# An expert's last two down panels ahead of the next expert's third gate panel, and a program order of its own for the last expert

## The chip, the cores and the metric

The kernel runs on one core of a Trainium2 chip. The metric is the device time of one execution in microseconds (us). Engines: PE (TensorE) multiplies, DVE (VectorE) and ACT (ScalarE) do elementwise work, POOL (GpSimd) issues indirect transfers, SP (SyncE) issues the other transfers. They run side by side and wait for one another on semaphores.

## What is computed

A decoder block: a mixer (gated linear attention beside a short convolution), then a mixture of experts, then an RMS norm. The change lies in the experts and the last norm:

```python
def moe_ffn(h, w_router, b_router, w_gate_up, b_gate_up, w_down, b_down):
    # 1024 tokens, top 4 of 32 experts, D = F = 1024
    ...
    gu = lax.ragged_dot(xs, w_gate_up, group_sizes) + b_gate_up[e_sorted]
    gate, lin = jnp.split(gu, 2, axis=-1)
    gate = jnp.minimum(gate, SWIGLU_LIMIT)
    lin = jnp.clip(lin, -SWIGLU_LIMIT, SWIGLU_LIMIT)
    act = (lin + 1.0) * (gate * jax.nn.sigmoid(SWIGLU_ALPHA * gate))
    out = lax.ragged_dot(act, w_down, group_sizes) + b_down[e_sorted]
    ...
    y = jnp.einsum("tkd,tk->td", out_pairs, gates.astype(out.dtype))
return rms_norm(x, g_final)          # x already holds x + moe_ffn(...)
```

All is float32. A product is made of three: each operand is split into a rounded high part and a low rest, and high x high, low x high and high x low are added up.

## The kernel before, in words

The tokens of an expert stand in tiles of 128 rows; a tile may have up to 32 further rows, its *spill*. Here there are 32 tiles, one after the other: 31 passes of a loop (`body`) and a last one written out behind it. Below, *expert* means such a tile, t its number, "spill expert" one that has spill rows.

**Panels.** The weights of an expert come in 12 panels of 1 MB (m = 0 to 11): m = 0 to 3 give the gate and linear columns of half j = 0, m = 4 to 7 those of half j = 1, m = 8 to 11 are the down product; m = 8, 9 use the activations of half 0 and m = 10, 11 those of half 1. A panel is 12 matmuls of 512 columns on PE (`products`, L2695), preceded by two bias matmuls where m is 0, 4 or 8.

**Order.** The table `ORDER` (L80) says which panel stands at position p of pass t: panels 4 to 9 of expert t at positions 0 to 5, then panels 0 to 3 of expert t + 1 at 6 to 9, then panels 10 and 11 of expert t at 10 and 11. All four engines walk the same positions. `TAIL` (L81) names the positions of the last expert.

**Splitting.** The split panels stand in four buffers (WS = 4). When PE has finished position p, ACT rounds the panel of position p + 4 into the buffer that came free (`split`, L2383, `m_w_hi`), and DVE then subtracts to get the low part (L2508, `m_w_lo`). PE starts position p + 4 when that low part is there (`wlo`).

**Activations.** When the gate columns of half j are done, ACT takes a sigmoid (L2394); DVE makes the activations in three instructions (`activate`, L2535, L2538, L2542); PE turns them with four transposes (`a_turn`, L2684: half 0 behind position 1, half 1 behind position 6); ACT rounds them (`a_split`, L2405, `m_a_hi`, both in position 2 and position 7); DVE subtracts the low part (L2560, `m_a_lo`, behind the instructions of positions 2 and 8). PE waits for this low part (semaphore `alo`) at position 4 for half 0 and at position 10 for half 1. On each engine instructions run strictly in the order written, so a late one holds up all behind it.

**Others.** A spill expert adds narrow matmuls on PE (`s_gate_up`, `s_down`: behind position 5 and behind position 11), and three short DVE instructions per half (`s_activate`, L2548 to L2555). `x_turn` (L2670) turns the next expert's tokens behind position 1. ACT writes the weighted result (`store`, L2418, behind position 11), and POOL adds it to the rows in memory (L2279, `y_rows`). After the last expert, SP reads all rows back (L2232), ACT makes sums of squares and roots (`root`, L2430 and L2432), DVE scales (`norm`, L2604), and the rows of the last expert itself are added on the core (L2625), normed (L2636) and sent by POOL (L2363).

Of the kernel before, what the change touches and what calls it, by code (L numbers as in the profile page):

```python
# [23 lines left out]
ALU = mybir.AluOpType  # L24
# [2076 lines left out]
def experts(nc, w_gate_up, w_down, h_rows, y_rows, slot_rows, cst, now, where, expert_f, b_split, raw, w_first, x_hi,  # L2101
# [15 lines left out]
    with ExitStack() as ctx:  # L2117
# [11 lines left out]
        gate_t, act_t = sb("gate_t", [P, NW]), sb("act_t", [P, 2, NW])  # L2129
# [8 lines left out]
        junk = half_slot(5, 0)  # L2138
        same_row = xs[:, 0:P // SPILL].rearrange("p k c -> p (k c)")
        stat, s_stat = xs[:, P // SPILL:P // SPILL + 3], xs[:, P // SPILL + 3]  # L2140
# [21 lines left out]
        def registers(eng, name="held"):  # L2162

            return [eng.alloc_register(f"{name}{i}") for i in range(7)]

        def about(eng, held, t):

            eng.load(held[0:4], now[0:1, bass.ds(t, 1), :])
            return [eng.snap(r, min_val=0, max_val=top) for r, top in zip(held, (1, MAX_SUPERS, 1, E - 1))]
# [6 lines left out]
        def spills_between(eng, held, t):  # L2176

            eng.load(held[6:7], where[0:1, bass.ds(t, 1), 3:4])
            return eng.snap(held[6], min_val=0, max_val=MAX_SUPERS)
# [10 lines left out]
        @block.sync  # L2190
        def _(sp):
            last = last_super(sp)
            held = registers(sp)

            def body(t, positions):
                hb, nb, _, e_next = about(sp, held, t)
                _, e = place_of(sp, held, t)
                for p in positions:
                    m, later = ORDER[p]
                    if m >= GU:  # L2200
                        sp.wait_ge(signals.s_dn, 4 * nb + (OPEN + m - (MP - 1)))
# [18 lines left out]
            sp.wait_ge(signals.wlo, count(last, 0))  # L2220
            sp.sem_inc(signals.waits_met, 1)
            sp.wait_ge(signals.s_gu, GU * nb + 5 * hb + OPEN)
            sp.sem_inc(signals.waits_met, 1)
            sp.dma_start(g[:, :], g_final.partition_broadcast(P)).then_inc(g_loaded, 16)
            for quarter in range(NG):
                sp.dma_start(g_quarter[SPILL * quarter:SPILL * (quarter + 1), :],
                             g_final[D // NG * quarter:D // NG * (quarter + 1)].partition_broadcast(SPILL)) \
                    .then_inc(g_loaded, 16)
            sp.wait_ge(signals.scattered, last + (OPEN + 1))
            sp.sem_inc(signals.waits_met, 1)  # L2230
            for i in range(TT):
                sp.dma_start(y_tile(i), y_rows[i * P:(i + 1) * P, :]).then_inc(y_loaded[i], 16)  # L2232
# [142 lines left out]
        def _(act):  # L2375
# [15 lines left out]
            def sigmoid(j, t):  # L2391
                act.wait_ge(signals.gate_done, 2 * t + (OPEN + j + 1))
                act.wait_ge(signals.activated, 2 * t + (OPEN + j))
                act.activation(gate_t[:, :], p_gate[j][:, :], ACT.Sigmoid, scale=ALPHA).then_inc(signals.sig, 1)  # L2394
# [18 lines left out]
            def store(t, hb, nb, hb_next, at):  # L2413
# [3 lines left out]
                for b in range(2):  # L2417
                    act.activation(y_out[:, b * NW:(b + 1) * NW], p_y[b][:, :], ACT.Copy,  # L2418
                                   scale=f32(slot_out[:, 0, 1:2])).then_inc(signals.y_stored, 1)
                with act.If(hb > 0):  # L2420
# [13 lines left out]

            def last_rows(hb, nb):
                act.wait_ge(signals.wlo, count(last, 1))
                act.sem_inc(signals.waits_met, 1)
                act.wait_ge(signals.s_gu, GU * nb + GU * hb + OPEN)
                act.sem_inc(signals.waits_met, 1)
                for i in range(TT):  # L2440
                    act.wait_ge(y_loaded[i], 16)
                    root(i, y_tile(i))
# [11 lines left out]
            def body(t, tail=False):  # L2454
                hb, nb, hb_next, _ = about(act, held, t)
                for p in range(MP):
# [4 lines left out]
                    if p in (2, 4) and not tail:  # L2461
                        act.wait_ge(signals.panel_done, count(t, p - 1))
                        x_split(p // 2 - 1, t + 1)
# [10 lines left out]
                    if p == 9 and not tail:  # L2474
                        sigmoid(0, t + 1)
                    if not tail:
                        act.wait_ge(signals.panel_done, count(t, p))
                        m, later = ORDER[(p + WS) % MP]
                        split(m, p + WS, t + (later + (p + WS) // MP))
                    elif p + WS < len(TAIL):  # L2480
                        act.wait_ge(signals.panel_done, count(t, p))
                        split(ORDER[TAIL[p + WS]][0], p + WS, t)
                if tail:
                    last_rows(hb, nb)
                else:
                    store(t, hb, nb, hb_next, count(t, MP - 1))
# [14 lines left out]
            body(last, tail=True)  # L2501

        @block.vector
        def _(dve):
# [27 lines left out]
            def activate(j, t, at):  # L2532

                dve.wait_ge(signals.sig, 2 * t + (OPEN + j + 1))
                dve.tensor_tensor(gate_t[:, :], p_gate[j][:, :], gate_t[:, :], ALU.mult).then_inc(signals.gated, 1)  # L2535
# [6 lines left out]
                dve.scalar_tensor_tensor(out=act_t[:, j], in0=gate_t[:, :], scalar=GATE_MAX,  # L2542
# [21 lines left out]
            def body(t, tail=False):  # L2564
                hb, nb, hb_next, _ = about(dve, held, t)
                for p in range(MP):
                    if p == 1:
                        dve.wait_ge(signals.panel_done, count(t, 4 - MP))
                        dve.wait_ge(signals.s_dn, 4 * nb + OPEN)
                        pick_expert(1, t, signals.picked_dn)  # L2570
                        s_activate(0, hb, nb)
                    if p == 2:
                        a_split(0, t)
                    if p == 3 and not tail:
# [3 lines left out]
                    if p == 4 and not tail:  # L2578
                        x_split(1, t + 1)
                    if p == 4:  # L2580
# [3 lines left out]
                    if p == 7 and not tail:  # L2584
# [5 lines left out]
                    if not tail:  # L2590
                        split(ORDER[(p + WS) % MP][0], p + WS, count(t, p + WS))
                    elif p + WS < len(TAIL):
                        split(ORDER[TAIL[p + WS]][0], p + WS, count(t, p + WS))
                if tail:
                    last_rows(t, hb, nb)
# [11 lines left out]
            def last_rows(t, hb, nb):  # L2607
# [8 lines left out]
                FIRST = 5  # L2616
# [42 lines left out]
            activate(0, 0, OPEN + 4)  # L2659
            with dve.Fori(0, last) as t:  # L2660
                body(t)
            body(last, tail=True)

        @block.tensor
        def _(pe):
# [95 lines left out]
            def body(t, tail=False):  # L2761
                hb, nb, hb_next, _ = about(pe, held, t)
                for p in range(MP):
# [27 lines left out]
                    if p == 4:  # L2791
                        s_turn(0, hb, nb)
                    if p == 5:
# [8 lines left out]
                    if p == 6:  # L2802
# [3 lines left out]
                        if not tail:  # L2806
                            pe.wait_ge(signals.spill_in, t + (OPEN + 1))
                            xs_turn(hb_next)
# [165 lines left out]
```

## Time and profile before

| | us |
|---|---|
| three runs: median (lowest to highest) | 2421.0 (2417.64 to 2421.53) |
| the profiled execution, first to last instruction (no other time of it is given) | 2425.3 |
| PE busy | 2362.7 (97%) |
| DVE busy | 1671.8 (69%) |
| ACT busy | 1273.2 (52%) |
| 16 DMA engines, queue of SP, share of the span | 61.2% |

Busy time says how much an engine did, not whether the rest waited for it: an engine at 69% may still be the one that PE waits for at one place in each pass. So what matters is where PE stands still, and what the engine that it waits for was doing just before. The experts take the part of the span from about 1094 us on.

### The profile page before, as it was taken

Reading aid. Unit: us, or ns where it says so; the run is one execution under the profiler, and the core shown is the slowest. Engines: PE = TensorE matmul, PEld = TensorE weight load, DVE = VectorE, ACT = ScalarE, POOL = GpSimd, SP = SyncE. Lnnn points to the kernel's source line nnn. Section 1 sums busy time; section 2 is a strip of 40 time slices with the busy share of each in tenths; the row PEclk is TensorE's granted clock in tenths of the full one; section 3 lists DMA queues with packets and bytes.
Section 4 is the critical chain, followed back from the end, with each engine's and each line's share of the span. In section 5 each row is a group of like instructions: output and inputs, shape, how many; then the busy total and the mean of one; then the engine's idle time right before and its main releaser. Section 6 shows DMA issues by size and latency. Waiting matters only on the chain.

```text
span 2425.3 us, 40227 instructions
## 1 busy us (share of the span) xinstructions
PE 2362.7 (97%) x13219; PEld 1877.2 (77%) x13316; DVE 1671.8 (69%) x1759; ACT 1273.2 (52%) x1352; POOL 386.6 (16%) x412
## 2 busy tenths in 40 slices
PE   9999999999999999979999999999999999999996
PEld 7887777888888887966788777777777887777775
DVE  5212546757766354367799887978877997788977
ACT  5314663322323121265677665767666776667766
POOL 0000000000000001462221212112212121212120
PEclk9999999999999999989999999999999999999998
DMA  5133234354434334448999898989889997989998
GB/s 128 35 48 53 69 92 104 79 70 75 81 72 177 111 138 134 149 166 295 323 377 380 314 329 283 383 304 380 302 292 331 386 379 268 343 311 377 343 342 301
DMA packets 264764, 553.25 MB, mean 228 GB/s; under 512 B 29449, under 2 KB 76297, under 8 KB 263570
## 3 DMA queue, kind: packets, MB, share of 16 engines
q1 hardware_dynamic: 241394, 497.22, 61.2%
q0 software_dynamic: 23296, 55.03, 8.1%
q8 instruction: 48, 0.79, 0.1%
q14 instruction: 26, 0.21, 0.0%
HBM read 501.18 MB, written 51.02 MB: 228 GB/s over the span
## 4 chain that ended last, share of the span: by engine, by line
PE 52%; DMA 1%; issue 1%; DVE 1%; ACT 0%; POOLq 0%; DVEq 0%; ACTq 0%
PE m_y L2700 5%; PE m_gate L2702 5%; PE m_gate L2700 5%; PE m_lin L2700 5%; PE m_lin L2702 5%; PE m_gate L2701 5%; PE m_lin L2701 5%; PE m_y L2702 5%; PE m_y L2701 5%; PE m_spill L2739 4%; PE m_spill L2751 2%; PE m_turn L2684 1%; PE m_lin L2708 1%; PE m_gate L2670 1%; PE m_lin L2670 1%
## 5 line engine op out<-in xcount | busy, mean ns | idle before, releaser
L2508 DVE TENSOR_TENSOR m_w_lo<-raw,m_w_hi 128x2048 fp32r<-128x2048 f32 x382 | 867.1, 2288 | 204.4 <-ACT m_w_hi L2383 202.2
L2383 ACT CAST m_w_hi<-raw 128x2048 fp32r<-128x2048 f32 x382 | 730.9, 1914 | 353.5 <-PE m_lin L2702 235.6
L121 PE MATMUL c_bank<-h_hi_r,ring_hi 128*128 128x512 f32 x656 | 259.0, 395 | 1.9 <-DVE qk_r L1427 0.9
L2700 PE MATMUL m_gate<-m_w_hi,x_hi 128*128 128x512 f32 x508 | 215.7, 425 | 0.0
L2700 PE MATMUL m_y<-m_w_hi,m_a_hi 128*128 128x512 f32 x512 | 211.0, 412 | 1.8 <-DVE m_a_lo L2560 1.8
L2702 PE MATMUL m_y<-m_w_hi,m_a_lo 128*128 128x512 f32 x512 | 200.5, 392 | 0.0
L2701 PE MATMUL m_y<-m_w_lo,m_a_hi 128*128 128x512 f32 x512 | 200.4, 391 | 0.0
L2702 PE MATMUL m_gate<-m_w_hi,x_lo 128*128 128x512 f32 x508 | 198.8, 391 | 0.0
L2700 PE MATMUL m_lin<-m_w_hi,x_hi 128*128 128x512 f32 x508 | 198.4, 390 | 0.0
L2702 PE MATMUL m_lin<-m_w_hi,x_lo 128*128 128x512 f32 x508 | 198.3, 390 | 0.0
L2701 PE MATMUL m_gate<-m_w_lo,x_hi 128*128 128x512 f32 x508 | 198.2, 390 | 0.0
L2701 PE MATMUL m_lin<-m_w_lo,x_hi 128*128 128x512 f32 x508 | 197.7, 389 | 0.0
L123 PE MATMUL c_bank<-h_lo_r,ring_hi 128*128 128x512 f32 x480 | 187.3, 390 | 0.0
L898 ACT CAST ring_hi<-ring_raw 128x512 fp32r<-128x512 f32 x126 | 78.5, 624 | 189.8 <-PE c_bank L124 140.9
L2279 POOL DMA_INDIRECT y_rows<-m_y_out,m_slot_out x31 | 83.7, 2699 | 514.4 <-ACT m_y_out L2418 269.4
L121 PEld LDWEIGHTS c_bank<-h_hi_r,ring_hi 128*128 128x128 f32 x656 | 123.1, 188 | 34.8 <-issue 7.1
L124 PE MATMUL c_bank<-h_hi_r,ring_raw_r 128*128 128x512 f32 x368 | 143.5, 390 | 0.0
L171 DVE TENSOR_TENSOR ring_raw_r<-ring_raw,ring_hi 128x2048 fp32r<-128x2048 f32 x25 | 57.6, 2303 | 109.8 <-ACT ring_hi L167 109.6
L167 ACT CAST ring_hi<-ring_raw 128x2048 fp32r<-128x2048 f32 x25 | 47.7, 1910 | 158.9 <-DMA ring_raw<-in_w_out 59.2
L1048 DVE TENSOR_TENSOR ring_hi<-ring_raw,ring_hi 128x512 fp32r<-128x512 f32 x126 | 86.8, 689 | 59.8 <-ACT ring_hi L898 59.8
L2700 PEld LDWEIGHTS m_y<-m_w_hi,m_a_hi 128*128 128x128 f32 x512 | 96.9, 189 | 29.7 <-issue 7.0
L2700 PEld LDWEIGHTS m_gate<-m_w_hi,x_hi 128*128 128x128 f32 x508 | 95.6, 188 | 23.0
(427 smaller groups left out, 4652.0 us busy)
## 6 DMA issues: line engine op xcount, KB each, us to landing
raw<-in_w_gate_up SPq DMA_DIRECT2D x512, 512.0 KB, 10.7
raw<-in_w_down SPq DMA_DIRECT2D x256, 512.0 KB, 14.6
ring_raw<-in_w_in SPq DMA_DIRECT2D x31, 1024.0 KB, 9.5
gates<-work POOLq DMA_DIRECT2D x32, 256.0 KB, 5.0
work<-gates SPq DMA_DIRECT2D x8, 1024.0 KB, 7.0
v<-in_x SPq DMA_DIRECT2D x8, 512.0 KB, 5.5
r_rows<-work POOLq DMA_DIRECT2D x16, 256.0 KB, 2.9
o_rows<-v SPq DMA_DIRECT2D x8, 512.0 KB
```

The source lines that it names most:

```text
L121: pe.matmul(out, left_hi(k), right_hi(k), start=first and k == kts[0], stop=False, skip_group_check=True)
L123: pe.matmul(out, left_hi(k), right_lo(k), start=False, stop=False, skip_group_check=True)
L124: mm = pe.matmul(out, left_lo(k), right_hi(k), start=False, stop=last and k == kts[-1], skip_group_check=True)
L898: act.copy(ring.form(m)[0], ring.block(n, *((0, 0), (0, 0), (1, 0), (1, 0), (0, 1), (1, 1), (0, 1))[f])) \
L1048: dve.tensor_tensor(lo, (a11, a11, a21, a21, a12, a22, a12)[f], f32(hi), ALU.subtract) \
L2279: pool.indirect_dma_start(out=y_rows[:, :], out_offset=bass.IndirectOffsetOnAxis(ap=slot_out[:, 0, 0:1], axis=0), in_=y_out[:, :], in_offs ...
L2383: act.copy(w_hi[:, p % WS].rearrange("p k b n -> p (k b n)"), raw[:, raw_slot(m)].rearrange("p k b n -> p (k b n)")).then_inc(signals.whi, 1)
L2508: dve.tensor_tensor(w_lo[:, p % WS].rearrange("p k b n -> p (k b n)"), raw[:, raw_slot(m)].rearrange("p k b n -> p (k b n)"), f32(w_hi[:, ...
L2700: pe.matmul(out, left_hi[:, kt], right_hi, start=False, stop=False, skip_group_check=True)
L2701: pe.matmul(out, left_hi[:, kt], right_lo, start=False, stop=False, skip_group_check=True)
L2702: mm = pe.matmul(out, left_lo[:, kt], right_hi, start=False, stop=kt == KT - 1, skip_group_check=True)
L2739: mm = pe.matmul(into(g), xs[:, 2 * (m % 4) + k], raw[:, raw_slot(m), k, :, P * g:P * g + P], start=False, stop=m % 4 == 3 and k == 1, ski ...
```

## The change

Panels 10 and 11 of expert t move from positions 10 and 11 to 8 and 9; panels 2 and 3 of expert t + 1 move from 8 and 9 to 10 and 11. With them move: PE's wait for the low part of half 1 (position 10 to 8), DVE's instruction that makes it (position 8 to 7, now directly behind the spill instructions), ACT's store (from behind position 11 to position 10), the sigmoid of the next expert's half 0 (position 9 to 11) and DVE's activation of it (position 10 to the start of the next pass). The last expert gets functions of its own: its half 1 is turned behind position 4 in place of 6, one of the eight roots is taken ahead of the rounding of half 1, and the first of the eight row tiles is read back earlier. Four registers more are bounded below at zero in each pass. The norm's statistics and its unused squares get places of their own or in the activations' tile.

```diff
-ORDER = [(m, 0) for m in range(4, 10)] + [(m, 1) for m in range(4)] + [(10, 0), (11, 0)]
-TAIL = (0, 1, 2, 3, 4, 5, 10, 11)
+ORDER = [(m, 0) for m in range(4, 10)] + [(0, 1), (1, 1), (10, 0), (11, 0), (2, 1), (3, 1)]
+TAIL = (0, 1, 2, 3, 4, 5, 8, 9)
+EARLY_ROOTS = 1
...
+            counted = [at_least_zero(eng, held[7 + i], held[i]) for i in range(3)] + [held[3]]
...
         @block.scalar
+            def last_body(t):
+                hb, nb, _, _ = about(act, held, t)
+                s_sigmoid(0, hb, nb)
+                for p in range(WS):
+                    if p == 2:
+                        a_split(0, t)
+                    if p == 3:
+                        sigmoid(1, t)
+                    act.wait_ge(signals.panel_done, count(t, p))
+                    split(ORDER[TAIL[p + WS]][0], p + WS, t)
+                as_copy(0, hb, nb)
...
+                for i in range(EARLY_ROOTS):
+                    tile_root(i)
+                a_split(1, t)
+                s_sigmoid(1, hb, nb)
+                as_copy(1, hb, nb)
+                last_rows(hb, nb)
...
-                    if p == 9 and not tail:
+                    if p == 10:
+                        store(t, count(t, 9))
+                    if p == 11:
                         sigmoid(0, t + 1)
...
         @block.vector
             def body(t):
                 hb, nb, hb_next, _ = about(dve, held, t)
+                activate(0, t, count(t, -1))
                 for p in range(MP):
...
                     if p == 7:
                         s_activate(1, hb, nb)
+                        a_split(1, t)
                         xs_copy(hb_next, nb + hb)
-                    if p == 8:
-                        a_split(1, t)
-                    if p == 10 and not tail:
-                        activate(0, t + 1, count(t, 9))
...
         @block.tensor
+                    if p == 8:
+                        pe.wait_ge(signals.alo, 2 * t + (OPEN + 2))
                     if p == 10:
-                        pe.wait_ge(signals.alo, 2 * t + (OPEN + 2))
                         s_turn(1, hb, nb)
...
+                    if p == 4 and tail:
+                        pe.wait_ge(signals.alo, 2 * t + (OPEN + 1))
+                        pe.wait_ge(signals.s_copied, 2 * nb + hb + OPEN)
+                        a_turn(1, t)
...
-                    if p == 6:
+                    if p == 6 and not tail:
```

What this makes of the program's order is shown at three places.

PE, where position 7 ends and position 8 begins. Before (`m_gate0` at position 8 is panel 2 of the next expert):

```order
L2700 MATMUL m_lin0<-m_w_hi,x_hi 128x512
L2701 MATMUL m_lin0<-m_w_lo,x_hi 128x512
L2702 MATMUL m_lin0<-m_w_hi,x_lo 128x512
L2769 REGISTER_ALU
L2700 MATMUL m_gate0<-m_w_hi,x_hi 128x512 [waits m_wlo]
```

and in the change (`m_y0` is panel 10):

```order
L2740 MATMUL m_lin0<-m_w_hi,x_hi 128x512
L2741 MATMUL m_lin0<-m_w_lo,x_hi 128x512
L2742 MATMUL m_lin0<-m_w_hi,x_lo 128x512
L2809 REGISTER_ALU
L2740 MATMUL m_y0<-m_w_hi,m_a_hi 128x512 [waits m_alo,m_wlo]
```

One panel behind the turning of half 1, PE now waits for DVE's low part of half 1 as well.

DVE, where that low part (`m_a_lo`) is made. Before, with the subtraction of position 11 ahead of it:

```order
L2546 UNCONDITIONAL_BRANCH
L2525 COMPARE_AND_BRANCH
L2526 ISA
L2527 REGISTER_ALU
L2528 COPY m_xs<-m_lin 128x256
L2525 UNCONDITIONAL_BRANCH
L2507 REGISTER_ALU
L2508 TENSOR_TENSOR m_w_lo<-raw,m_w_hi 128x2048
L2560 TENSOR_TENSOR m_a_lo<-m_turn,m_a_hi 128x512
```

and in the change, behind the subtraction of position 10 (the rows between the branches run for spill experts alone):

```order
L2538 REGISTER_ALU
L2539 TENSOR_TENSOR m_w_lo<-raw,m_w_hi 128x2048
L2577 COMPARE_AND_BRANCH
L2578 ISA
L2579 TENSOR_TENSOR m_gate_s<-m_spill,m_gate_s 128x128
L2581 REGISTER_ALU
L2582 TENSOR_SCALAR m_act_s<-m_spill 128x128
L2586 SCALAR_TENSOR_TENSOR m_act_s<-m_gate_s,m_act_s 128x128
L2577 UNCONDITIONAL_BRANCH
L2591 TENSOR_TENSOR m_a_lo<-m_turn,m_a_hi 128x512
```

It moved ahead by one 128x2048 subtraction; the one of position 10 still stands ahead of it.

DVE, at the start of a pass. Before:

```order
L2660 ISA
L2168 TENSOR_LOAD now
L2169 ISA
L2507 ISA
L2508 TENSOR_TENSOR m_w_lo<-raw,m_w_hi 128x2048
```

and in the change (`m_activations` holds the gate and the activations):

```order
L2700 ISA
L2175 TENSOR_LOAD now
L2170 ISA
L2565 ISA
L2566 TENSOR_TENSOR m_activations<-m_gate,m_activations 128x512
L2567 ISA
L2568 REGISTER_ALU
L2569 TENSOR_SCALAR m_activations<-m_lin 128x512
L2573 SCALAR_TENSOR_TENSOR m_activations<-m_activations 128x512
L2538 REGISTER_ALU
L2539 TENSOR_TENSOR m_w_lo<-raw,m_w_hi 128x2048
```

The activation of half 0 now runs behind all twelve subtractions of the pass before.

## Rows read from the trace of the kernel before

**Rows 1.** The page, part 1: busy us (share of the span) xinstructions

```profile
PE 2362.7 (97%) x13219; PEld 1877.2 (77%) x13316; DVE 1671.8 (69%) x1759; ACT 1273.2 (52%) x1352; POOL 386.6 (16%) x412
```

**Rows 2.** Waits of PE, 1125 to 2395 us: us in total, times, longest

```profile
PE m_lin L2708 <- issue: 6.2, 33, 0.3
```

**Rows 3.** Groups by line, 1120 to 2395 us

```profile
L2279 POOL DMA_INDIRECT y_rows<-m_y_out,m_slot_out x31 | 83.7, 2699 | 514.4 <-ACT m_y_out L2418 269.4 <-ACT m_ys_out L2424 223.2 <-issue 21.8
L2286 POOL DMA_INDIRECT y_rows<-m_ys_out,m_slot_out x13 | 20.8, 1597 | 4.0 <-issue 4.0
```

**Rows 4.** Timeline, no spill, positions 6 to 9: start, us, instruction, [idle before <-releaser]

```profile
2244.65 6.69 DVE L2508 TENSOR_TENSOR m_w_lo<-raw,m_w_hi 128x2048 fp32r<-128x2048 f32 x3
...
2246.44 0.60 PE L2684 MATMUL m_turn<-ident,m_act_t 128*128 128x128 f32 x4
2246.63 1.92 ACT L2383 CAST m_w_hi<-raw 128x2048 fp32r<-128x2048 f32 x1 [1.27 <-PE m_lin L2702]
...
2248.46 0.57 ACT L2405 CAST m_a_hi<-m_turn 128x512 fp32r<-128x512 f32 x1
...
2249.64 0.39 PE L2700 MATMUL m_gate<-m_w_hi,x_hi 128*128 128x512 f32 x1
...
2254.00 0.68 DVE L2560 TENSOR_TENSOR m_a_lo<-m_turn,m_a_hi 128x512 fp32r<-128x512 f32 x1
...
2254.60 2.28 DVE L2508 TENSOR_TENSOR m_w_lo<-raw,m_w_hi 128x2048 fp32r<-128x2048 f32 x1
```

**Rows 5.** Timeline of DVE in a spill expert

```profile
2332.58 0.28 DVE L2548 TENSOR_TENSOR m_gate_s<-m_spill,m_gate_s 128x128 f32<-128x128 f32 x1
...
2333.58 2.29 DVE L2508 TENSOR_TENSOR m_w_lo<-raw,m_w_hi 128x2048 fp32r<-128x2048 f32 x1
```

**Rows 6.** Timeline where one pass ends and the next begins, no spill

```profile
2223.40 0.68 DVE L2535 TENSOR_TENSOR m_gate_t<-m_gate,m_gate_t 128x512 f32<-128x512 f32 x1
...
2224.78 0.69 DVE L2542 SCALAR_TENSOR_TENSOR m_act_t<-m_gate_t,m_act_t 128x512 f32<-128x512 f32 x1
2224.85 1.91 ACT L2383 CAST m_w_hi<-raw 128x2048 fp32r<-128x2048 f32 x1 [0.80 <-PE m_y L2702]
...
2225.39 4.49 DVE L2508 TENSOR_TENSOR m_w_lo<-raw,m_w_hi 128x2048 fp32r<-128x2048 f32 x2
...
2230.55 0.60 PE L2684 MATMUL m_turn<-ident,m_act_t 128*128 128x128 f32 x4
```

**Rows 7.** The chain that ended last: start us, us, what (one such row a pass)

```profile
1907.51 0.44 PE m_gate L2670 x4
...
1943.52 0.44 PE m_gate L2670 x4
...
2019.60 0.44 PE m_gate L2670 x4
...
2067.21 0.44 PE m_gate L2670 x4
```

**Rows 8.** Timeline of PE, the last expert's last two panels

```profile
2398.99 0.66 PE L2684 MATMUL m_turn<-ident,m_act_t 128*128 128x128 f32 x4 [0.43 <-DVE m_act_t L2542]
2401.42 0.50 PE L2700 MATMUL m_y<-m_w_hi,m_a_hi 128*128 128x512 f32 x1 [1.77 <-DVE m_a_lo L2560]
...
2402.94 0.63 PE L2700 MATMUL m_y<-m_w_hi,m_a_hi 128*128 128x512 f32 x1
...
2408.41 0.39 PE L2702 MATMUL m_y<-m_w_hi,m_a_lo 128*128 128x512 f32 x1
```

**Rows 9.** Stretches: A:B us, PE busy (x), granted PE clock, DMA share, GB/s

```profile
2402.86:2406.27 3.41, 3.41 (x9) 0.50 1.03 411
...
1052.00:1055.40 3.40, 2.15 (x19) 1.00 0.70 275
```

**Rows 10.** Timeline of PE, a shorter wait in the routing part

```profile
1053.26 0.95 PE L1968 MATMUL g_p_low<-g_xT,g_wr 128*32 128x128 f32 x7 [1.25 <-ACT g_xT L1728]
```

**Rows 11.** Timelines of ACT and DVE behind the last expert

```profile
2401.36 1.28 ACT L2432 ACT_TABLE_LOAD   x1
...
2410.03 1.41 DVE L2625 SCALAR_TENSOR_TENSOR m_y_out<-m_y,m_slot_out,xg 128x512 f32<-128x512 f32 x2
...
2415.72 1.28 DVE L2636 SCALAR_TENSOR_TENSOR m_y_out<-m_y_out,m_xs,raw 128x1024 f32<-128x1024 f32 x1
```

More of the change, by code:

```diff
@@ L2162, in registers, with at_least_zero @@
         def registers(eng, name="held"):
-            return [eng.alloc_register(f"{name}{i}") for i in range(7)]
+            return [eng.alloc_register(f"{name}{i}") for i in range(11)]
+        def at_least_zero(eng, bounded, loaded):
+            eng.reg_alu(bounded, loaded, 0, ALU.max)
+            return bounded
         def about(eng, held, t):
             eng.load(held[0:4], now[0:1, bass.ds(t, 1), :])
-            return [eng.snap(r, min_val=0, max_val=top) for r, top in zip(held, (1, MAX_SUPERS, 1, E - 1))]
+            counted = [at_least_zero(eng, held[7 + i], held[i]) for i in range(3)] + [held[3]]
+            return [eng.snap(r, min_val=0, max_val=top) for r, top in zip(counted, (1, MAX_SUPERS, 1, E - 1))]
         def place_of(eng, held, t):
@@ L2219, in _ @@
             hb, nb, _, _ = about(sp, held, last)
-            sp.wait_ge(signals.wlo, count(last, 0))
+            sp.wait_ge(signals.wlo, count(last, -1))
             sp.sem_inc(signals.waits_met, 1)
-            sp.wait_ge(signals.s_gu, GU * nb + 5 * hb + OPEN)
+            sp.wait_ge(signals.s_gu, GU * nb + 4 * hb + OPEN)
             sp.sem_inc(signals.waits_met, 1)
[L2224 to L2228, printed above, removed]
             sp.wait_ge(signals.scattered, last + (OPEN + 1))
@@ L2231, in _ @@
             for i in range(TT):
+                if i == 1:
+                    sp.wait_ge(signals.wlo, count(last, 0))
+                    sp.sem_inc(signals.waits_met, 1)
+                    sp.wait_ge(signals.s_gu, GU * nb + 5 * hb + OPEN)
+                    sp.sem_inc(signals.waits_met, 1)
+                    sp.dma_start(g[:, :], g_final.partition_broadcast(P)).then_inc(g_loaded, 16)
+                    for quarter in range(NG):
+                        sp.dma_start(g_quarter[SPILL * quarter:SPILL * (quarter + 1), :],
+                                     g_final[D // NG * quarter:D // NG * (quarter + 1)].partition_broadcast(SPILL)) \
+                            .then_inc(g_loaded, 16)
                 sp.dma_start(y_tile(i), y_rows[i * P:(i + 1) * P, :]).then_inc(y_loaded[i], 16)
@@ L2393, in sigmoid @@
                 act.wait_ge(signals.activated, 2 * t + (OPEN + j))
-                act.activation(gate_t[:, :], p_gate[j][:, :], ACT.Sigmoid, scale=ALPHA).then_inc(signals.sig, 1)
+                act.activation(gate_t, p_gate[j][:, :], ACT.Sigmoid, scale=ALPHA).then_inc(signals.sig, 1)
             def s_sigmoid(j, hb, nb):
@@ L2433, in root, with tile_root @@
                                scale=1.0 / D).then_inc(rooted, 1)
+            def tile_root(i):
+                act.wait_ge(y_loaded[i], 16)
+                root(i, y_tile(i))
             def last_rows(hb, nb):
[L2436 to L2442, printed above, removed]
+                for i in range(EARLY_ROOTS, TT):
+                    tile_root(i)
                 act.wait_ge(summed, 2)
@@ L2460, in body @@
                         a_split(0, t)
-                    if p in (2, 4) and not tail:
+                    if p in (2, 4):
                         act.wait_ge(signals.panel_done, count(t, p - 1))
@@ L2473, in body @@
                         as_copy(1, hb, nb)
-                    if p == 9 and not tail:
+                    if p == 10:
+                        store(t, count(t, 9))
+                    if p == 11:
                         sigmoid(0, t + 1)
[L2476 to L2486, printed above, removed]
+                    act.wait_ge(signals.panel_done, count(t, p))
+                    m, later = ORDER[(p + WS) % MP]
+                    split(m, p + WS, t + (later + (p + WS) // MP))
+                s_store(hb, nb, hb_next)
             for m in range(2, 4):
@@ L2500, in _ @@
                 body(t)
-            body(last, tail=True)
+            last_body(last)
         @block.vector
@@ L2562, in a_split, with picked_down, last_body @@
                                   ALU.subtract).then_inc(signals.alo, 1)
-            def body(t, tail=False):
-                hb, nb, hb_next, _ = about(dve, held, t)
-                for p in range(MP):
+            def picked_down(t, nb):
+                dve.wait_ge(signals.panel_done, count(t, 4 - MP))
+                dve.wait_ge(signals.s_dn, 4 * nb + OPEN)
+                pick_expert(1, t, signals.picked_dn)
+            def last_body(t):
+                hb, nb, _, _ = about(dve, held, t)
+                activate(0, t, count(t, -1))
+                for p in range(WS):
                     if p == 1:
-                        dve.wait_ge(signals.panel_done, count(t, 4 - MP))
-                        dve.wait_ge(signals.s_dn, 4 * nb + OPEN)
-                        pick_expert(1, t, signals.picked_dn)
+                        picked_down(t, nb)
                         s_activate(0, hb, nb)
@@ L2573, in body @@
                         a_split(0, t)
-                    if p == 3 and not tail:
+                    if p == 3:
+                        activate(1, t, count(t, 3))
+                    split(ORDER[TAIL[p + WS]][0], p + WS, count(t, p + WS))
+                a_split(1, t)
+                s_activate(1, hb, nb)
+                last_rows(t, hb, nb)
+            def body(t):
+                hb, nb, hb_next, _ = about(dve, held, t)
+                activate(0, t, count(t, -1))
+                for p in range(MP):
+                    if p == 1:
+                        picked_down(t, nb)
+                        s_activate(0, hb, nb)
+                    if p == 2:
+                        a_split(0, t)
+                    if p == 3:
                         x_split(0, t + 1)
@@ L2577, in body @@
                         pick_expert(0, t + 1, signals.picked_gu)
-                    if p == 4 and not tail:
+                    if p == 4:
                         x_split(1, t + 1)
-                    if p == 4:
                         activate(1, t, count(t, 3))
@@ L2615, in last_rows @@
                 dve.wait_ge(g_loaded, 16 * (NG + 1))
-                FIRST = 5
+                FIRST = 4
                 for i in range(FIRST):
```

40 lines of the change are left out of this document (20 added, 20 removed).

## Prediction

> **What bounds the kernel now.** I read the page first, then PE's waits over the experts, then the timelines of the places that the change touches. The page says that PE is busy 97% of the span [rows 1]; the list of waits says it more sharply: from 1125 to 2395 us PE lost 6.2 us in all, in 33 gaps of at most 0.3 us at the loop's own branches, and not once did it wait for DVE, ACT or a transfer [rows 2]. So in the 31 passes PE is the bound, the change takes no matmul away, and nothing can be won there but those 6 us. Whatever makes PE wait in a pass is added to the time, 31 times (31 scatters, 13 of them with spill [rows 3]). Only behind the last pass is there idle time to win. All numbers are of one execution with a span of 2425.3 us; it stands 4.3 us above the median of 2421.0 us, and I add the changes to that median.
>
> **The wait at position 8.** In the timeline without spill, position 6 ends and the turning of half 1 begins at 2246.44; four transposes and one panel later, at 2249.64, position 8 starts [rows 4]. The change lets PE start there only when DVE has made `m_a_lo`, and DVE does that behind the subtraction of position 10. That subtraction needs ACT's rounding of panel 10's buffer, which begins only when position 6 has ended: 2246.63 + 1.92 = 2248.55. Then DVE: one subtraction takes 6.69 / 3 = 2.2 and `m_a_lo` 0.68. So, however idle DVE was (the few hundredths of a signal between engines left out):
>
> 2248.55 + 2.2 + 0.68 = 2251.4, against 2249.64: a wait of 1.8 us. This is the floor; nothing that the change moves shortens it.
>
> DVE was not idle there. Its three subtractions of positions 8 to 10 run without a gap from 2244.65 to 2251.3, since the activation of half 1 stands ahead of them [rows 4], and the change keeps that. So `m_a_lo` would be there at 2251.3 + 0.68 = 2252.0 and the wait is 2.3 us. Before, it ended at 2254.68, and that was just in time: a panel takes 2.76 us (the 3.20 above without the 0.44 of four transposes [rows 7]), and it was wanted two panels later, at 2255.2.
>
> In a spill expert PE's narrow matmuls behind position 5 give DVE time to catch up, so the floor of 1.8 holds, but the three spill instructions stand between the subtraction and `m_a_lo`: from 2332.58 to the next instruction at 2333.58 they take 1.0 us [rows 5]. PE may have the next spill's transposes first, some 0.2 us. The wait is 1.8 + 1.0 - 0.2 = 2.6 us.
>
> Sum: 18 x 2.3 + 13 x 2.6 = 75 us. Bounds: 31 x 1.8 = 56 us at the floor, 31 x 2.8 = 87 us where the spill instructions are paid in full in every pass.
>
> **The activation of half 0.** Before, it ran in position 10 from 2223.40 to 2225.39, 2.0 us [rows 6]. Now it stands behind the last subtraction of the pass, and that one behind ACT's rounding when position 11 has ended. In rows 6 that rounding begins at 2224.85 and ends at 2226.76; subtraction 2.2 (half of the 4.49), activation 2.1 to its end: 2231.1. PE wants to turn half 0 at 2230.55. So PE waits 0.6 us, where no spill work stands between the passes. With spill work between them PE comes later by more than that (the 47.6 us below has four pieces of it in 11.6 us) and waits for nothing. Passes without any spill work repeat every 36.0 us (1907.51 to 1943.52) against 47.6 with it (2019.60 to 2067.21) [rows 7]; 10 of the 30 intervals are of the short kind: 10 x 0.6 = 6 us. Bounds: 0, and 18 x 0.6 = 11 us.
>
> **Moves that I cost at nothing.** ACT's store, 1.3 us, now comes between the roundings of positions 13 and 14; ACT then rounds 0.5 us later, hidden by the buffers' four positions of lead, which the 0.6 us above already uses at the pass's end. The loads on SP's queue follow the new order, but each slot is still asked for twelve positions ahead; a longer pass only eases them. The registers' bounds: the 33 gaps above are such branch work, so 0 to 0.3 us a pass, 0 to 9 us; I take 0, since matmuls already queued cover them.
>
> **Behind the last pass.** Before, PE lost 0.43 + 1.77 us around the last turning, and then ran for 3.4 us at a granted clock of 0.50, which is 1.2 GHz in place of 2.4 [rows 8, 9]: half of it, 1.7 us, is lost. The early turning takes most of these 3.9 us away. But the end is set by DVE's chain of norms, whose last ends at 2415.72 + 1.28 = 2417.0 [rows 11], and this hangs on ACT's roots. With one root ahead of the rounding of half 1 and branches between, the table of the root (1.28 us [rows 11]) has to be loaded a second time, with one more load back for the square: 2.6 us. I take a gain of 1 us, between 4 and a loss of 1.
>
> So far 75 + 6 - 1 = +80 us.
>
> **The clock.** In these rows PE waited 0.43, turned for 0.66, waited 1.77, and the clock fell 1.4 us after that [rows 8, 9]. A wait of 1.25 us within other work did not make it fall [rows 9, 10]. The new waits, 2.3 to 2.6 us in one piece, are longer than either, but with full work on both sides. Each fall costs 1.7 us as above. None of 31 gives 0, all give 53 us. Since the nearest row with a fall had work in the middle and less idle in one piece, I let about half of the waits pull the clock down: 16 x 1.7 = 27 us.
>
> The Trainium skill (TensorE: Matmul & The Clock Gate, section "HAM oscillation — how this bites in real kernels") names only idle gaps longer than those priced here as what brings the low clock back again and again. By that rule no wait here would cost clock and the sum would stay at +80 us; the trace speaks against it, since its waits in rows 8 are shorter still.
>
> **Forecast:** 2421 + 80 + 27 = **2528 us**, 4.4% slower.
>
> **Rivals.**
>
> 1. *The same waits, the clock stays (at most a few falls).* For it: the waits of rows 8 came as two with only 0.66 us of work between them; here full panels stand on both sides. Time: 2421 + 80 = 2501 us, 2482 at the floor of 1.8 us a pass.
> 2. *Nearly every wait pulls the clock down.* For it: the 1.77 us of rows 8. Time: 2421 + 80 + 53 = 2554 us.
> 3. *Faster: the low part is in time.* Place: position 8; point from which it decides: `m_a_lo` must end within 3.2 us of the end of position 6 (2246.44 to 2249.64) in place of the 5.0 (2251.4) or more. Then a pass costs what it did, and the earlier store decides: the last scatter, and with it the reading back of the rows, comes two panels (5.4 us) sooner, and PE's 3.9 us behind the last pass are gone: 2421 - 4 to 2421 - 8, about 2415 us. Against it: ACT's 1.92 and DVE's 2.2 alone make 4.1 us, and both stand ahead of `m_a_lo` in the program.
> 4. *No difference:* the gain of rival 3 eaten up by the second load of the table, within 0.2% of 2421, for which the wait of position 8 would have to be missing too.
>
> **How the numbers follow.** About half of the falls (8 to 24 of 31): 0.55. Rival 1: 0.22. Rival 2: 0.14. Longer waits than I see, because DVE falls behind (12 subtractions of 2.2 and two activations of 2.0 are 30.4 of the 36.0 us of a pass without spill): 0.05, up to 2580. Rival 3: 0.03, rival 4: 0.01. The range takes in rival 1 except its floor, and rival 2 with the upper bound of the waits partly: 2488 to 2558 us. A measurement of this kernel tells 0.2% (4.8 us) from no change; slower by more than that 0.96, faster 0.03, the same 0.01.
>
> **What would show it.** In the profile of the change PE's list of waits gains a line `m_y` waiting for DVE's `m_a_lo`, 31 or 32 times, some 2.3 to 2.6 us each, about 75 us in all, and one of the turning (`m_turn`) waiting for DVE's activations, some ten times 0.6 us. Passes without spill repeat every 39 us, or some 40.6 with a fall of the clock, in place of 36.0. The row of granted clocks shows values under 9 in the slices of the experts. DVE's and ACT's durations stay. Were the waits at position 8 there, but under 1.8 us, the order on ACT or DVE would be other than I read it; were they there without falls of the clock, the +27 us is the wrong term; were there no wait, the whole forecast is wrong.

## The result and the profile after

| | us |
|---|---|
| the change: median (lowest to highest of 4) | 2550.2 (2547.91 to 2552.44) |
| before, beside it: median (lowest to highest of 4) | 2419.9 (2417.64 to 2421.53) |
| ratio, 95% interval | 1.0538 (1.0525 to 1.0550): slower by 130.3 us |
| forecast | 2528, range 2488 to 2558 |

The profiled execution of the change has a span of 2546.2 us. The same view of PE's waits over the experts (1125 to 2515 us) that had one line before [rows 2]: engine, line, releaser, us in total, times, longest.

```profile
PE m_y L2740 <- DVE m_a_lo L2591: 72.7, 31, 2.6
PE m_lin L2748 <- issue: 17.7, 33, 1.7
PE m_turn L2724 <- DVE m_activations L2573: 4.7, 11, 0.4
```

The first and the third line are the two waits forecast, in number and nearly in size. The second stands before with 6.2 us [rows 2], but those 6.2 us are no idle time. All instructions of the bias matmuls' line on PE and on its weight loads, first in the kernel before (two of its lines), then in a run shown further down, "The tail alone" (one line): times, ns lowest/median/highest, first and last start.

```profile
L2708 PEld LDWEIGHTS m_gate<-b_split,m_pick x64: 95/96/103, 1093.3 to 2380.7; 128*128 128x128 bf16 x64
...
L2708 PE MATMUL m_lin<-b_split,m_pick x64: 379/379/634, 1093.7 to 2380.9; 128*128 128x512 bf16 x64
```

```profile
L2749 PE MATMUL m_gate<-b_split,m_pick x64: 387/390/606, 1089.0 to 2375.8; 128*128 128x512 bf16 x64
```

The traces of the kernel before and of the change have 64 weight loads for the bias of the gate columns and no record of the 64 matmuls; the traces of all runs further down have both. The 33 gaps before stand ahead of the bias matmul of the linear columns, just where the gate's is missing, and the run with before's order in the loop has no such gap. So PE lost nothing there before, and of the 17.7 us in the change some 11.5 are real, which nobody forecast.

The timeline around position 8 of a pass without spill, in the change (start, us, instruction, idle time before it and its releaser):

```profile
1230.63 4.49 DVE L2539 TENSOR_TENSOR m_w_lo<-raw,m_w_hi 128x2048 fp32r<-128x2048 f32 x2
...
1232.23 0.58 ACT L2418 CAST m_a_hi<-m_turn 128x512 fp32r<-128x512 f32 x1
...
1233.18 0.39 PE L2742 MATMUL m_lin<-m_w_hi,x_lo 128*128 128x512 f32 x1
...
1235.03 0.69 DVE L2591 TENSOR_TENSOR m_a_lo<-m_turn,m_a_hi 128x512 fp32r<-128x512 f32 x1
...
1235.86 0.47 PE L2740 MATMUL m_y<-m_w_hi,m_a_hi 128*128 128x512 f32 x1 [2.29 <-DVE m_a_lo L2591]
```

This is rows 4 after the change. ACT has the rounded activations ready at 1232.8, but DVE makes the low part only at 1235.03, behind its subtractions, and PE stands from 1233.57 to 1235.86.

Then the clock. Stretches A:B, PE busy (x), PE weight loads, DVE, ACT, POOL, granted PE clock, DMA share, GB/s: behind the wait above, behind an equally long one, and over all experts.

```profile
1237.10:1240.50 3.40, 3.40 (x10) 2.62 (x9) 0.81 (x1) 0.19 (x1) 0.00 (x0) 0.50 1.02 393
...
1318.00:1324.00 6.00, 6.00 (x28) 4.93 (x28) 3.08 (x2) 2.87 (x2) 0.00 (x0) 1.00 1.03 396
...
1125.00:2515.00 1390.00, 1290.88 (x7657) 995.50 (x7747) 1057.26 (x829) 846.68 (x681) 243.77 (x246) 0.97 0.87 305
```

```profile
1317.30 0.47 PE L2740 MATMUL m_y<-m_w_hi,m_a_hi 128*128 128x512 f32 x1 [2.29 <-DVE m_a_lo L2591]
```

The same 2.29 us of waiting was followed by a fall of the clock to 0.50 (1.2 GHz) for 3.4 us in one pass and not in another. Over the experts there are 21 such stretches (the first begins at 1141.5, the last at 2401.0), each 0.0 to 1.5 us behind a wait for `m_a_lo`. The mean of 0.97 says the same: 21 x 3.4 x 0.5 = 36 us of 1390 are lost. Among these waits length doesn't decide: one of 2.06 us was followed by a fall, one of 2.61 us was not.

The periods, from the chain of waits (one `x_turn` a pass; [rows 7] had 36.0):

```profile
1214.93 0.44 PE m_gate L2710 x4
...
1255.63 0.44 PE m_gate L2710 x4
...
1296.35 0.44 PE m_gate L2710 x4
...
1335.43 0.44 PE m_gate L2710 x4
```

40.70 us with a fall (the first two), 39.08 without (the last two), as forecast (40.6 and 39).

The unforeseen line leads to the instructions that load the next pass's four numbers into registers (`now`, in `about`). All of that line over the experts: engine's queue, times, ns lowest/median/highest, first and last start. Before:

```profile
L2168 PEldq TENSOR_LOAD <-now x32: 329/332/348, 1161.4 to 2403.2; - x32
L2168 DVEq TENSOR_LOAD <-now x31: 341/344/357, 1159.3 to 2383.1; - x31
```

In the change:

```profile
L2175 DVEq TENSOR_LOAD <-now x31: 344/712/1076, 1155.8 to 2505.0; - x31
L2175 PEldq TENSOR_LOAD <-now x31: 329/338/1642, 1157.8 to 2499.4; - x31
```

PE's load takes up to 1.64 us in place of 0.33; over all passes the loads of PE are 11.5 us longer than at 0.34 us each, as much as the real gaps. One of the long ones ran from 1420.7 to 1422.3 (1609 ns); PE then began its next pass some 1.4 us late (1.6 in the trace, with a matmul unrecorded). What else was under way there:

```profile
1418.05 1.72 POOL L2292 DMA_INDIRECT y_rows<-m_y_out,m_slot_out  x1 [24.88 <-ACT m_y_out L2431]
```

The scatter of the expert's rows, issued until 1419.8; in the list of transfers such a scatter lands 6.6 us (median) after its issue. Before, the scatter began behind PE's load or at most 0.6 us ahead of it; the change stores two panels earlier. Set beside the start of the scatter, the 15 loads of PE over 0.7 us are those that began 2.7 to 4.2 us behind it, in passes with spill work at their head. Where the load began 1.7 us or more ahead of the scatter, or 5.9 us or more behind its start, it took 0.33 to 0.34 us.

Behind the last pass, ACT's timeline shows the two further loads of a table that the prediction named:

```profile
2520.22 1.28 ACT L2447 ACT_TABLE_LOAD   x1
...
2522.30 1.28 ACT L2445 ACT_TABLE_LOAD   x1
...
2524.76 1.28 ACT L2447 ACT_TABLE_LOAD   x1
```

### The profile page after: what moved, and what is told of

The parts are those of the page before. It is cut to its first block, busy times and chain, and to the rows that moved or that the text cites. A ratio compares the mean times of both kernels' runs of the same rounds, so it can differ in the third digit from the quotient of the medians.

```text
span 2546.2 us, 40369 instructions
## 1 busy us (share of the span) xinstructions
PE 2398.8 (94%) x13219; PEld 1896.9 (74%) x13316; DVE 1674.4 (66%) x1759; ACT 1272.3 (50%) x1354; POOL 366.1 (14%) x412
## 4 chain that ended last, share of the span: by engine, by line
PE 36%; issue 9%; DVE 6%; ACT 3%; DMA 1%; DVEq 1%; POOLq 0%; ACTq 0%
PE m_y L2740 4%; PE m_y L2742 4%; PE m_y L2741 4%; PE m_spill L2779 3%; ACT m_w_hi L2396 3%; PE m_lin L2742 3%; PE m_gate L2742 3%; PE m_gate L2740 3%; PE m_lin L2740 3%; PE m_gate L2741 3%; PE m_lin L2741 3%; DVE m_w_lo L2539 2%; PE m_spill L2791 2%; DVE m_a_lo L2591 1%; DVE x_lo L2550 1%
## 5 line engine op out<-in xcount | busy, mean ns | idle before, releaser
L2740 PE MATMUL m_y<-m_w_hi,m_a_hi 128*128 128x512 f32 x512 | 223.3, 436 | 73.6 <-DVE m_a_lo L2591 73.6
L2742 PE MATMUL m_y<-m_w_hi,m_a_lo 128*128 128x512 f32 x512 | 213.2, 416 | 0.0
L2741 PE MATMUL m_y<-m_w_lo,m_a_hi 128*128 128x512 f32 x512 | 213.0, 416 | 0.0
L2740 PEld LDWEIGHTS m_y<-m_w_hi,m_a_hi 128*128 128x128 f32 x512 | 104.3, 204 | 111.8 <-DVE m_w_lo L2539 46.8
L2292 POOL DMA_INDIRECT y_rows<-m_y_out,m_slot_out x31 | 57.6, 1858 | 474.7 <-ACT m_y_out L2431 453.9
L2271 POOL DMA_INDIRECT xg<-h_rows,slot_in x32 | 59.4, 1857 | 454.6 <-issue 237.6
```

The source lines that it names most:

```text
L2271: pool.indirect_dma_start(out=xg[:, :], out_offset=None, in_=h_rows[:, :], in_offset=bass.IndirectOffsetOnAxis(ap=slot_in[:, 0, 0:1], axis ...
L2740: pe.matmul(out, left_hi[:, kt], right_hi, start=False, stop=False, skip_group_check=True)
L2741: pe.matmul(out, left_hi[:, kt], right_lo, start=False, stop=False, skip_group_check=True)
L2742: mm = pe.matmul(out, left_lo[:, kt], right_hi, start=False, stop=kt == KT - 1, skip_group_check=True)
```

## The experiments

All are edits of the change, each compared with before on its own chip (medians of before 2419.1 to 2421.1 us; differences to the change's 2550.2 us can be off by as much as these differ). The theory: the loss is the wait for `m_a_lo`, the falls of the clock that it causes, and the scatter that falls on the register loads. The rivals are given with each run.

### The low part one step earlier

```diff
         @block.scalar
...
-                    if p == 7:
+                    if p == 6:
                         a_split(1, t)
...
         @block.vector
...
+                    if p == 6:
+                        a_split(1, t)
                     if p == 7:
                         s_activate(1, hb, nb)
-                        a_split(1, t)
```

> The change, with the rounding of half 1's turned activations (ACT) and the subtraction of their low part (DVE) each one step earlier: ahead of the rounding and the subtraction of the panel of position 10 and not behind them. Nothing else differs. Theory (the new wait at position 8 and the falls of the clock behind it make the loss): PE's waits for the low part go from 73 us to under 8 us, the falls of the clock go from 21 to at most 3, and the time from 2550 to 2550 - 68 - 34 = about 2448 us (2438 to 2456). Rival 1 (the falls come from the other new gaps, at the loop's branch and at the turning of half 0): the waits go, some 20 falls stay, about 2482 us. Rival 2 (what is moved ahead makes the low parts of the panels late at positions 9 and 10): waits for these of 1 us and more appear, above 2490 us.

Measured: 2431.6 us, ratio 1.0050 (1.0035 to 1.0066). PE's waits from 1125 us on:

```profile
PE m_turn L2725 <- DVE m_activations L2573: 5.1, 12, 0.4
PE m_gate L2749 <- issue: 2.7, 10, 0.5
PE m_y L2741 <- DVE m_a_lo L2591: 0.8, 1, 0.8
```

The 31 waits are gone (the 0.8 us is the last expert's), and not one fall of the clock is left in the passes. Against its own before the run is 12.4 us slower: of the 130 us, 118 are back, with the change's order of panels untouched. So it was not the order of the panels but the order of two small instructions behind it. The run is 16 us faster than expected. About 9 of these are register loads (gaps 2.7 us in place of the real 11.5, which I had left standing: eight loads that began 2.7 us behind the scatter took 0.36 to 0.49 us here and 0.72 to 1.64 in the change; why stays open). The rest is that the waits went almost whole (72 us for the expected 68), and with them the time in which PE runs empty and fills again, some 5 us by the price worked out below.

### Work in place of the wait

```diff
+                    if p == 8 and not tail:
+                        for i in range(10):
+                            pe.matmul(p_gate[1][:, :], x_hi[:, i % KT], w_hi[:, p % WS, i % 2, 0], start=True,
+                                      stop=True, skip_group_check=True)
                     if p == 8:
                         pe.wait_ge(signals.alo, 2 * t + (OPEN + 2))
```

> The change with ten matmuls of 512 columns more in each pass, put where PE waits for half 1's low part (into a bank that is free there; their result is not used). Ten take 10 x 0.23 = 2.3 us, about the wait that they fill. Theory (it is PE's idle time at position 8 that makes the clock fall): what remains of the waits is under 10 us, the falls go from 21 to at most 3, and the time is 2550 - 36 + 2 = about 2516 us (2508 to 2524). Rival 1 (the falls come from other gaps or from the load of the chip as a whole): some 20 falls, about 2550 us. Rival 2 (the matmuls delay the low part itself): waits stay, about 2600 us.

Measured: 2512.4 us, ratio 1.0384 (1.0369 to 1.0400), 37.8 us less than the change although PE does 310 matmuls more. Waits for the low part 2.9 us, no fall of the clock in the passes. This is nearly the price of the clock by itself (some 3 us of it are register loads, with 8.5 us of gaps in place of 11.5): a pass without spill takes the same 39.0 us as the passes of the change without a fall, and none takes 40.7.

With five matmuls in place of ten:

> The change with five matmuls of 512 columns more in each pass where PE waits for half 1's low part, in place of the ten of the run before: 1.14 us of the 2.1 to 2.6 us are filled, 0.95 to 1.45 us stay idle. Theory (it needs the longer idle time: 1.25 us did not make the clock fall in the rows of before): 0 to 3 falls, about 2514 us. Rival (a shorter wait makes it fall too, only less often): 8 to 15 falls, 2526 to 2540 us. Waits for the low part in total: 36 to 44 us with both.

Measured: 2515.2 us, ratio 1.0393 (1.0377 to 1.0409). Waits and granted clock:

```profile
PE m_y L2740 <- DVE m_a_lo L2591: 35.6, 32, 1.4
```

```profile
1125.00:2505.00 1380.00, 1319.30 (x7972) 1012.52 (x7970) 1080.43 (x859) 869.13 (x715) 244.46 (x246) 1.00 0.89 313
```

PE stands idle 31 times for 0.84 to 1.39 us, and the clock never falls. So in this kernel, between full panels, waits of up to 1.39 us did not bring it down, and waits of 2.06 to 2.61 us did in 21 of 31 cases.

### The scatter and the register loads

First the store back behind the last step of the pass, then, with the store left early, a wait of POOL that holds the scatter alone:

```diff
-                    if p == 10:
-                        store(t, count(t, 9))
...
+                store(t, count(t, 9))
                 s_store(hb, nb, hb_next)
```

> The change with ACT's store of the expert's rows back behind the rounding of position 11's step, so that the scatter starts some 5 us later; the panels keep the change's order. Theory (the scatter's transfer lengthens the register loads at the head of the pass): PE's gaps at the branch go from 17.7 to 6 to 8 us, its loads from up to 1.6 us to 0.3 us, DVE's load from 1.0 to 0.3 us, which also brings the activation of half 0 forward by up to 0.7 us, so that the waits of the turning go from 5 to 0 to 3 us: 2550 - 11 - 3 = about 2536 us. Rival (the bounds make the gaps): 2550 us, the gaps as in the change.

```diff
             def scatter(t, hb, nb):
                 pool.wait_ge(signals.y_stored, 2 * t + (OPEN + 2))
                 pool.sem_inc(signals.waits_met, 1)
+                pool.wait_ge(signals.panel_done, count(t + 1, 0))
+                pool.sem_inc(signals.waits_met, 1)
```

> The change with one wait more on POOL: the scatter starts only when PE has finished position 0 of the next pass. ACT's store stays early. This parts the two things that the run with the late store moved together. Theory (it is the scatter's transfer that lengthens the register loads at the head of the pass): gaps at the branch from 17.7 to under 2 us, PE's loads at most 0.4 us, the tail 1 to 2 us longer since the rows come later: 2550 - 14 + 1 = about 2537 us, with falls of the clock between 18 and 22 (2530 to 2542). Rival (ACT's store, two instructions in the place where they stand now, is what holds up the head of the pass): gaps 17 us as in the change, about 2551 us.

Measured: 2532.6 us, ratio 1.0465 (1.0450 to 1.0480), and 2535.2 us, ratio 1.0461 (1.0447 to 1.0476). PE's waits with the late store, and the register loads with the late scatter:

```profile
PE m_y L2739 <- DVE m_a_lo L2590: 73.6, 32, 2.6
PE m_turn L2723 <- DVE m_activations L2572: 5.1, 12, 0.4
PE m_gate L2747 <- issue: 0.2, 1, 0.2
```

```profile
L2175 PEldq TENSOR_LOAD <-now x32: 328/333/343, 1160.0 to 2512.6; - x32
...
L2175 DVEq TENSOR_LOAD <-now x31: 340/345/359, 1158.1 to 2492.5; - x31
```

Both take the gaps away, and in both the longest load is back at 0.34 us on PE. The second moves nothing but the scatter, so ACT's store is not the cause, and the four bounds, which both keep, are not either; no run takes the bounds out by themselves. The time came back by 17.6 and 15.0 us. About 11.5 of these are the gaps: the other 6.2 of the 17.7 us go because these two traces have the matmuls' records. In the profiles 18 and 19 falls of the clock came in place of 21, which is 5 and 3 us, while the later rows cost the end 1.5 us; the 2 to 3 us left over are less than single runs of either kernel differ (10.0 and 8.4 us). The waits of the turning stayed, against the expectation: DVE's longer load was not what delayed the activation of half 0.

### The tail alone

The panels and all that moved with them back as before; the last expert's own order and the bounds stay.

```diff
-ORDER = [(m, 0) for m in range(4, 10)] + [(0, 1), (1, 1), (10, 0), (11, 0), (2, 1), (3, 1)]
-TAIL = (0, 1, 2, 3, 4, 5, 8, 9)
+ORDER = [(m, 0) for m in range(4, 10)] + [(m, 1) for m in range(4)] + [(10, 0), (11, 0)]
+TAIL = (0, 1, 2, 3, 4, 5, 10, 11)
...
```

> The change with the panels back in the order of before, and with them the wait, the low part, the store, the sigmoid and the activation of half 0: what is left of the change is the last expert's own order and the four bounds. Theory (the bounds cost nothing; the tail gains about 1.4 us, the change's +1.3 us behind the last x_turn less the 2.3 and 0.4 us of waits in that stretch, which are not the tail's): about 2418 us (2415.5 to 2420.5) against 2419.1 of before. Rival 1 (the bounds cost up to 0.3 us a pass): 2421 to 2428 us, with PE's gaps at the branch above the 6.2 us of before. Rival 2 (the rows are scattered two panels later here than in the change, so the early root stalls ACT and with it the last low part): the wait before the last panels is 2 us or more, 2421 to 2425 us.

Measured: 2422.0 us, ratio 1.0009 (1.0000 to 1.0018). The loop's periods are those of before to 0.2 us each, so the bounds cost nothing. The last wait for the low part is 2.0 us (1.77 before [rows 8]): ACT takes the early root ahead of the rounding that PE is waiting for. From the last `x_turn` to the end the profile shows 77.4 us against 74.4 before. The tail by itself is no gain; rival 2 of this run holds.

### The rest of the waits

To the run with the early low part, the activation of half 0 ahead of the last subtraction of the pass, without and with the late store:

```diff
-                activate(0, t, count(t, -1))
                 for p in range(MP):
...
+                    if p == 11:
+                        activate(0, t + 1, count(t, 11))
                     split(ORDER[(p + WS) % MP][0], p + WS, count(t, p + WS))
```

> The run with the early low part (2431.6 us) and, besides, DVE's activation of half 0 ahead of the last subtraction of the pass and not behind it. Theory (12 waits of the turning, 0.43 us each, and 0.17 us each for PE to run empty and fill again): the waits go, 2431.6 - 7 = about 2424 us (2422 to 2427). Rival 1 (the subtraction, now 2 us later, is late at position 3): waits of PE for m_w_lo take their place, 2431 us or more. Rival 2 (the turning is held by something else): 2431 us with the same 12 waits.

> The run before this one with the store back behind the last step of the pass as well. Theory (the scatter's transfer at the head of the pass still costs some 3 us there): gaps at the branch under 0.5 us, about 2421 us (2418.5 to 2423.5), no faster than before, since only the matmuls of a pass are left. Rival (the later scatter costs the tail what the pass wins): 2424 us.

Measured: 2423.8 us, ratio 1.0015 (1.0006 to 1.0024), and 2423.8 us, ratio 1.0016 (1.0007 to 1.0025). The waits of the turning are gone from the passes (one of 0.4 us is left, in the last expert). The late store wins 2.4 us in the loop and loses 3.2 at the end (72.8 us from the last `x_turn` against 76.1): equal. The expected 2421 us was 3 us too low, by this loss.

Last, to the run with the early low part and the early activation and with the early store, the low part one subtraction earlier still on DVE, and no early root:

```diff
-EARLY_ROOTS = 1
+EARLY_ROOTS = 0
 DVE
-                    if p == 6:
+                    if p == 5:
                         a_split(1, t)
```

> The run with the early low part and the early activation (2423.8 us), with two edits more: DVE's low part of half 1 one subtraction earlier still (ahead of that of position 9), and no root ahead of the rounding of half 1 in the last expert. Theory: passes without spill go from 36.2 to 36.0 us (10 x 0.2 = 2 us), and the second and third loads of a table by ACT behind the last expert are gone (the low part 0.8 us earlier, the norms done about 2 us earlier): 2423.8 - 4 = about 2420 us, the same as before (2420.0) within 0.2%: the order has nothing to win, since PE's matmuls are all that is left of a pass. Rival 1 (DVE, waiting for the turned activations in the middle of its subtractions, is late at position 9): 2424 us or more, with waits for m_w_lo. Rival 2 (the earlier scatter is worth more once the waits are gone): under 2415 us, faster than before.

Measured: 2417.4 us, ratio 0.9984 (0.9975 to 0.9993): 3.6 us faster than before and 133 us faster than the change. ACT and DVE behind the last expert:

```profile
2391.37 0.59 ACT L2418 CAST m_a_hi<-m_turn 128x512 fp32r<-128x512 f32 x1 [2.37 <-PE m_turn L2726]
...
2393.03 1.28 ACT L2447 ACT_TABLE_LOAD   x1
```

```profile
2392.74 0.68 DVE L2591 TENSOR_TENSOR m_a_lo<-m_turn,m_a_hi 128x512 fp32r<-128x512 f32 x1
...
2407.38 1.29 DVE L2678 SCALAR_TENSOR_TENSOR m_y_out<-m_y_out,m_stat,raw 128x1024 f32<-128x1024 f32 x1
```

One load of the table in place of three, and the low part follows DVE's last subtraction at once. The end comes 70.7 us after the last `x_turn` in place of 74.4: the whole gain is there. It is less than the 0.2% that the prediction took as the least to be told from no change, though the interval, 0.9975 to 0.9993, lies below 1.

## Why the prediction was right, and where its sizes were off

Its main case came true: PE, the bound of every pass, waits at position 8 for DVE. The sum, with what was measured in the place of each term:

| term | forecast us | measured us |
|---|---|---|
| wait at position 8 | 75 | 72.7 (31 waits) |
| wait of the turning of half 0 | 6 | 4.7 (11 waits) |
| PE running empty and filling again at these 42 waits | not seen | 7 |
| falls of the clock | 27 (16 of 31) | 36 (21 of 31) |
| head of the pass: register loads | 0 (bounds 0 to 9) | 11.5 (17.7 less 6.2 of missing records) |
| behind the last pass | -1 | -1.8 |
| sum | 107 | 130 |

In the two profiled executions the time from the first `x_turn` to the end grew from 1304.5 to 1433.1 us, by 128.6; the medians differ by 130.3. So the terms close within 2 us. The waits were sized nearly right. What was left out (7 and 11.5 us) and the falls (9 us more) came on top, and the time stayed inside the range because it had room for more falls, not because these terms had been seen.

- *The wait.* 2.29 us without spill (forecast 2.3), 2.42 or 2.61 with spill (2.6), 2.06 to 2.10 in passes without spill of their own whose successor has some. The floor of 1.8 us that I derived from ACT's rounding and DVE's subtraction holds only for the order as written: the early low part had no wait at all. As rival 3 had it, the low part had to come within 3.2 us; it needed two lines in other places to do so.
- *Running empty.* A period without a fall grew by 39.08 - 36.0 = 3.08 us for 2.29 + 0.43 = 2.72 of waits. In the rows a matmul lasts 0.39 us and the next starts 0.23 after it, so a wait, counted from the end of the last one, hides 0.16 us; two waits, 0.32, against the 0.36 of the period. I had taken the wait as the whole price: 42 x 0.17 = 7 us. No run tests this term by itself.
- *The clock.* The step "about half of the waits" was a guess between none and all, and 21 is within its 8 to 24. The price of one fall was right: (40.70 - 39.08) = 1.6 us. Rival 1 is refuted by the rows at 0.50, and that it is the idle time which pulls the clock down is shown by the two runs that filled it. The Trainium skill (TensorE: Matmul & The Clock Gate, section "HAM oscillation — how this bites in real kernels") names only longer idle gaps, by which no clock would be lost; 21 falls behind waits of 2.06 to 2.61 us speak against it.
- *The head of the pass.* This is the step that failed, under "Moves that I cost at nothing": ACT's store was held to be hidden and the head of the pass taken at 0. I looked at ACT's time for the store and not at the scatter that it releases. The runs with the late store and the late scatter show the cause. The forecast's bound of 9 us, meant for the bounds of the registers, was the wrong mechanism, and too small. It was also read off the 33 gaps that are missing records; without them PE lost nothing in the passes before, and the 6 us that the prediction left to be won were not there.
- *Behind the last pass.* From the last `x_turn` to the end 75.7 us (2470.53 to 2546.2) against 74.4 (2350.97 to 2425.3), of which 3.1 are the last pass's waits counted above: -1.8. The extra loads of a table came as forecast. The gain is owed to the earlier scatter: with the same tail, the early store ends 72.8 us and the late store 76.1 us after the last `x_turn` (the two runs with the early activation), and the tail alone, without the earlier scatter, gains nothing.

## What to carry to other kernels

Before a consumer is moved ahead, list the short instructions that make its operand and where each stands in its engine's queue: a panel moved by two steps needs them moved by two steps as well, and here two lines decided over 118 us. A wait of an otherwise full TensorE cost more here than its length, by refilling and by the clock; putting work into it, even useless work, showed how much. An earlier store is also an earlier transfer: look at what runs while it is in flight. And before a gap is called idle time, count the records of the instructions that should stand in it.

## What was not expected of the hardware

- Register loads from on-chip memory took longer while a scatter of 128 rows was in flight: up to 1.64 us on PE, 1.08 on DVE and 0.73 on ACT in place of 0.33, 0.34 and 0.31. Three of them that began at different times (one of POOL's for another table at 1370.3, DVE's at 1371.6, PE's at 1371.9) all ended at 1372.6. Which part of the scatter holds them wasn't tried.
- The clock's fall did not follow the length of the wait: 2.06 us with a fall, 2.61 us without, none of 31 at 0.84 to 1.39 us.
